# First six k tiles of the second forget unit formed in the first stage and put back later, own-row products paired in 512 columns, and w_in packed by block

## Chip, cores and metric

One Trainium2 chip, all 8 cores, one program on each. The time is the device time in microseconds of the slowest core; a comparison uses the median of several runs.

## What is computed

One layer of a hybrid decoder. Both head groups read `h` through one input projection, and one output projection follows.

```python
h = (_layernorm_noaffine(x) * (1.0 + scale[:, None]) + shift[:, None]).astype(x.dtype)
proj = h @ w_in[l]
rq, rk, rv, rg, hq, hf, hi, hg = jnp.split(proj, SPLIT_POINTS, axis=-1)
...
ret = _rmsnorm(ret).reshape(B, T, RET_WIDTH) * jax.nn.silu(rg.astype(jnp.float32))
...
hgo = _hgrn2(hq.reshape(B, T, HG_HEADS, HG_DK), hf.reshape(B, T, HG_HEADS, HG_DK),
             hi.reshape(B, T, HG_HEADS, HG_DV), lb)
...
mixed = jnp.concatenate([ret, hgo], axis=-1).astype(x.dtype)
y = mixed @ w_out[l]
z = ALPHA * x + gate[:, None] * y
x = (_layernorm_noaffine(z) * ln_w[l] + ln_b[l]).astype(x.dtype)
```

`x` is 1024 x 2048 float32, `w_in` 2048 x 7168. `scale`, `shift` and `gate` are products of a vector `c` with `w_ada`. The forget gates `hf` of a head run through `log` and cumulative sums; keys, queries and values of that head then meet in scores and a state.

## The kernel before

Each core owns 128 of the 1024 rows, and its rows are put last (tile 7). What a head needs of all rows (forget gates, keys, values) each core forms for all 8 row tiles; what only its own rows need (queries, gates) it forms for its own tile. Every product is exact to about fp32: each operand is split into a high and a low fp32r part, and three matmuls are made (`PARTS`, high x high, high x low, low x high). Contraction runs over 16 tiles of 128 (`k`), two of which form a step `kp` (`STEPS = 8`).

**The ring.** Weights come in steps of 256 KB (128 partitions x 512 words: two k tiles of 256 columns) through a ring of 8 slots. `RING_STEPS` is their order; a load into a slot waits until the step eight places earlier was used. SyncE issues the loads in order (`ring_load`, L607), ScalarE copies the high part (`w_hi`, L1117), VectorE makes the low part (`w_lo`, L1566; GpSimd for the steps "early" and some of w_out), TensorE waits for that. `SPLITS_AT` fixes in which step of the program ScalarE and VectorE split which ring steps: those up to eight places ahead. All engines are strictly in order, and the chains of the heads are written between the splits (`chains`, L1372 on ScalarE, L1839 on VectorE).

**First stage.** The 32 blocks of `w_mod` (1 MB each) stream through 7 buffers: 4 of their own (`ada_in`) and 3 freed buffers of `x` (`ada_buffers`). VectorE multiplies each with the condition vector (`mod_column`, two per k), ScalarE forms row block k of `h` and its high part, VectorE the low part (`low_h`). As soon as tile k of `h` is there, TensorE makes 12 matmuls of 512 columns for the forget gates of head pair 0 (`first_forget`, L781, PSUM banks `main`) and 21 matmuls of 256 columns for the values of head pair 0 over the 7 foreign tiles (`early_values`, L799, banks own, sc0, sc1, aux).

**Units.** After this come the units of `UNIT`: "hq" 0 and "hv" 0 (own rows, 8 steps of 6 matmuls of 256 columns each), then "hf" 1, "hi" 1, "hf" 2, "hi" 2, "hf" 3, "hi" 3, "rk" 0, "rk" 1 and the rest. A step of unit "hf" 1 is `all_step` (L753: 24 matmuls of 512 columns into the four `main` banks), `own_step` (L818: hq of pair 1), another `own_step` for the step kind "also" (hg of pair 0) and a load of w_gate, which VectorE sums (`gate_add`, L1595). Jobs beside a step (`SIDE_JOBS`) turn and combine what the chains of head pair 0 have made: `qturn`, four `kturn`, `scores0`, `scores1`, `hg_state`, `hg_o`.

**The chain of head pair 0.** ScalarE: `forget_exps` (L1286), two `Ln`, one `Exp`, `forget_keys` (L1304). VectorE: `running_decay` and `cumulate_logs` (L1760, L1768), `level_args` (L1787). GpSimd: `decay_keys` (L2093). ScalarE: `level_exps` (L1330), `copy_hq` (L1323). GpSimd: `level_products` (L2107). Only then can TensorE make `scores0`. VectorE reads the turned keys (`copy_keys`, L1775) and the scores (`select_scores`, L1799). ScalarE reads the own-row bank (`read_own`, L1162).

## Time and profile before

| | us |
|---|---|
| median of 3 runs | 869.43 (866.99 to 870.19) |
| the profiled execution, its own time | 875.86 |
| span of its slowest core (core 6) | 874.0 |
| spans of the 8 cores | 864.1 to 874.0 |

| engine | busy us | share |
|---|---|---|
| TensorE matmul | 802.8 | 92% |
| TensorE weight load | 732.3 | 84% |
| VectorE | 544.6 | 62% |
| ScalarE | 393.7 | 45% |
| GpSimd | 193.6 | 22% |

The span is the time from the first to the last instruction of a core; the execution's own time has 1.9 us more around it. A row of the timeline gives start, duration, engine, line, operation and operands; in brackets the idle time before it and who ended it. In the chain of waits each piece is start, duration and what the end hung on. Matmuls are pipelined, so a single one's duration is longer than the distance from one start to the next; a chain piece over many matmuls shows the distance.

### The profile page before, as it was taken

The page shows a single profiled execution, that of the slowest core. Times are in us where ns is not written, and L with a number is a line of the kernel's source. Part 1 is how long each engine was busy: PE and PEld are TensorE (multiplying, and loading weights), DVE is VectorE, ACT ScalarE, POOL GpSimd, SP SyncE. Part 2 cuts the span into 40 slices and gives each one's busy share as a digit, 9 for nine tenths or more (in the row PEclk, how much of TensorE's full clock was granted, in tenths as well). Part 3 has the DMA queues.
Part 4 walks back from the last instruction along what each step waited for, and adds up shares of the span by engine and source line. Part 5 has one row for each costly group of instructions (what it writes and reads, how often), then busy time and mean ns, then how long its engine had stood idle before and what let it go on. Part 6 is the DMA issues. An engine that isn't in the chain of part 4 may idle for free.

```text
span 874.0 us, 13192 instructions; the slowest of 8 cores (864.1 to 874.0 us)
## 1 busy us (share of the span) xinstructions
PE 802.8 (92%) x5201; PEld 732.3 (84%) x5201; DVE 544.6 (62%) x821; ACT 393.7 (45%) x660; POOL 193.6 (22%) x207
## 2 busy tenths in 40 slices
PE   2659887799999999999999999999999999999993
PEld 2648776788899988899888999999999888888882
DVE  4599988548546744337442384455648658774878
ACT  3744353673156312462224623225356555553770
POOL 3510111006002400006000051364111523320340
PEclk9968999989999999999999999999999988999888
DMA  8999998555545546544434344454466554542992
GB/s 276 333 331 335 337 326 262 147 142 128 132 117 144 124 107 132 110 127 127 105 88 134 109 116 114 109 160 123 115 185 184 152 179 151 171 128 76 283 317 94
DMA packets 99949, 149.24 MB, mean 171 GB/s; under 512 B 7448, under 2 KB 73328, under 8 KB 94384
## 3 DMA queue, kind: packets, MB, share of 16 engines
q1 hardware_dynamic: 98944, 146.99, 58.8%
q0 software_dynamic: 224, 1.31, 0.5%
q8 instruction: 41, 0.67, 0.3%
q10 hardware_dynamic: 720, 0.10, 0.1%
q14 instruction: 20, 0.16, 0.1%
HBM read 147.33 MB, written 1.05 MB: 170 GB/s over the span
## 4 chain that ended last, share of the span: by engine, by line
PE 72%; DVE 11%; DMA 7%; issue 3%; ACT 3%; POOL 2%; DVEq 1%; ACTq 0%; POOLq 0%
PE main L717 48%; PE own L717 12%; PE sc L717 7%; DMA w_raw<-w_in 4%; DVE ada_in L1548 3%; PE aux L717 3%; DVE x_in L1548 2%; DMA x_in<-w_mod 2%; POOL x_in L2002 2%; DVE h_lo L1578 1%; DMA ada_in<-w_mod 1%; DVE w_low L1569 1%; ACT lnx_t L1132 1%; ACT h_hi L1134 1%; PE sc L939 1%
## 5 line engine op out<-in xcount | busy, mean ns | idle before, releaser
L1569 DVE TENSOR_TENSOR w_low<-w_raw,w_high 128x512 fp32r<-128x512 f32 x229 | 168.2, 761 | 167.6 <-ACT w_high L1124 167.2
L1124 ACT ACTIVATE w_high<-w_raw 128x512 fp32r<-128x512 f32 x242 | 148.8, 629 | 249.6 <-DMA w_raw<-w_in 246.9
L717 PE MATMUL main<-w_high,h_hi 128*128 128x256 f32 x640 | 183.1, 286 | 2.6 <-DVE w_low L1569 1.8
L717 PE MATMUL main<-w_high,h_lo 128*128 128x256 f32 x640 | 181.4, 283 | 0.0
L717 PE MATMUL main<-w_low,h_hi 128*128 128x256 f32 x640 | 181.4, 283 | 0.0
L717 PE MATMUL main<-h_hi,w_high 128*128 128x512 f32 x256 | 104.7, 409 | 27.1 <-DVE h_lo L1578 27.0
L717 PEld LDWEIGHTS main<-w_high,h_hi 128*128 128x128 f32 x640 | 123.2, 192 | 3.1 <-DVE w_low L1569 3.1
L717 PEld LDWEIGHTS main<-w_low,h_hi 128*128 128x128 f32 x640 | 123.2, 193 | 0.0
L717 PEld LDWEIGHTS main<-w_high,h_lo 128*128 128x128 f32 x640 | 123.2, 192 | 0.0
L717 PE MATMUL main<-h_hi,w_low 128*128 128x512 f32 x256 | 102.0, 398 | 0.0
L717 PE MATMUL main<-h_lo,w_high 128*128 128x512 f32 x256 | 102.0, 398 | 0.0
L717 PEld LDWEIGHTS main<-h_hi,w_high 128*128 128x128 f32 x256 | 49.8, 195 | 38.7 <-issue 29.6
L717 PE MATMUL own<-w_high,h_hi 128*128 128x256 f32 x240 | 69.4, 289 | 4.5 <-DVE w_low L1569 4.5
L2102 POOL COPY k_own<-g_k 128x128 f32<-128x128 f32 x8 | 4.4, 545 | 297.4 <-DVE g_s L1765 297.4
L717 PE MATMUL own<-w_high,h_lo 128*128 128x256 f32 x240 | 69.1, 288 | 0.0
L717 PE MATMUL own<-w_low,h_hi 128*128 128x256 f32 x240 | 69.0, 288 | 0.0
L717 PEld LDWEIGHTS main<-h_hi,w_low 128*128 128x128 f32 x256 | 49.4, 193 | 10.9
L717 PEld LDWEIGHTS main<-h_lo,w_high 128*128 128x128 f32 x256 | 49.8, 194 | 9.1
L1606 DVE SCALAR_TENSOR_TENSOR gate_acc<-w_raw,vecs,gate_acc 128x512 f32<-128x512 f32 x60 | 54.3, 905 | 1.4 <-DMA w_raw<-w_gate 0.3
L717 PEld LDWEIGHTS own<-w_high,h_hi 128*128 128x128 f32 x240 | 47.0, 196 | 7.0 <-DVE w_low L1569 5.4
L1548 DVE CUSTOM_DVE_ANT_0 ada_in<-ada_in,cond_bc,smalls_t 128x2048 f32<-128x2048 f32 x21 | 51.1, 2442 | 2.5 <-DMA ada_in<-w_mod 2.5
L717 PEld LDWEIGHTS own<-w_low,h_hi 128*128 128x128 f32 x240 | 47.2, 196 | 1.6
(339 smaller groups left out, 1618.9 us busy)
## 6 DMA issues: line engine op xcount, KB each, us to landing
w_raw<-w_in SPq DMA_DIRECT2D x224, 256.0 KB, 4.4
ada_in<-w_mod SPq DMA_DIRECT2D x21, 1024.0 KB, 18.8
w_raw<-w_gate SPq DMA_DIRECT2D x64, 256.0 KB, 4.5
x_in<-w_mod SPq DMA_DIRECT2D x11, 1024.0 KB, 16.9
ew_raw<-w_out SPq DMA_DIRECT2D x33, 256.0 KB, 7.9
x_in<-x SPq DMA_DIRECT2D x8, 1024.0 KB, 17.9
x_raw<-x SPq DMA_DIRECT2D x16, 448.0 KB, 3.9
w_raw<-w_out SPq DMA_DIRECT2D x18, 256.0 KB, 9.4
```

The costliest lines, as they stand in the source:

```text
L717: return nc.tensor.matmul(*a, skip_group_check=True, **k)
L939: last = nc.tensor.transpose(bank[:, i * P:(i + 1) * P], k_dec_of(n)[:, part // 2, t * P:(t + 1) * P], ident[:])
L1124: fn(high_of(step), raw_of(step), ACT.Copy).then_inc(w_hi_ready, 1)
L1132: fn(lnx_t[:, k, :], lnx_t[:, k, :], ACT.Identity, bias=shift_t[:, k:k + 1], scale=scale1_t[:, k:k + 1])
L1134: fn(h_hi[:, k, :], lnx_t[:, k, :], ACT.Copy).then_inc(h_made, 1)
L1548: nc.vector.tensor_tensor_reduce(out=block, in0=block, in1=cond_bc[:], scale=1.0, scalar=ada_bias[:, n % 2 * NK + k:n % 2 * NK + k + 1], o ...
L1569: tt(low_of(step), raw_of(step), high_of(step).bitcast(F32), ALU.subtract).then_inc(w_lo_ready["dve"], 1)
L1578: tt(h_lo[:, k, :], lnx_t[:, k, :], h_hi[:, k, :].bitcast(F32), ALU.subtract).then_inc(h_ready, 1)
L1606: stt(out=gate_acc[:], in0=w_raw[:, slot, :], scalar=cond[:, k:k + 1], in1=gate_acc[:], op0=ALU.mult, op1=ALU.add).then_inc(gate_used, 1)
L2002: gts(x_in[t][:], x_in[t][:], rstd_t, offset, ALU.mult, ALU.add).then_inc(x_normed, 1)
L2102: nc.gpsimd.tensor_copy(k_own[:, cc * P:(cc + 1) * P], g_k[:, cc, OWN])
```

## The change

Three things are changed together.

1. The ring steps 0 to 2 of the forget gates of unit "hf" 1 (k tiles 0 to 5) are loaded and multiplied in the first stage (`second_forget`), into the banks own, sc0, sc1 and aux. ScalarE copies the four banks to an SBUF buffer `part` at k = 6, the values of head pair 0 then take these banks (two k tiles of values per k from 6 to 11), and VectorE writes `part` into the four `main` banks once head pair 0's gates were read (`place_part`). `part` lies where `ada_in0` was, which is used for blocks 0 to 11 only: six buffers remain.
2. Unit "hv" 0 is gone: its product is paired with that of "hq" 0. Where a unit has two own-row products ("hq" 0, "hf" 1, "rk" 0, "rk" 1), one matmul of 512 columns makes both (`pair_step`), each on one k tile. Steps 3, 4 and 5 of the forget gates of "hf" 1 run in unit "hq" 0 before its steps 2, 4 and 6, steps 6 and 7 in unit "hf" 1 at its steps 3 and 7. Chains and side jobs of head pair 0 are placed earlier.
3. `w_in` is rearranged outside the kernel into blocks of 128 x 512 words, so that a ring load reads 2 KB rows; the values of the first stage are still read in rows of 1 KB.

```diff
-UNIT.append(("hv", 0, None, C_HI))
...
+ALSO[UNIT_NO["hq", 0]] = C_HI
...
+H1 = UNIT_NO["hf", 1]
+PART_STEPS = 3
+PART_AT = {(UNIT_NO["hq", 0], 2): 3, (UNIT_NO["hq", 0], 4): 4, (UNIT_NO["hq", 0], 6): 5, (H1, 3): 6, (H1, 7): 7}
...
+for _kp in range(STEPS):
+    FRONT_RING.append([("all", 0, _kp)])
+    if _kp < PART_STEPS:
+        FRONT_RING[-1].append(("all", H1, _kp))
+    elif _kp < 2 * PART_STEPS:
+        FRONT_RING[-1] += [("early", 0, 2 * (_kp - PART_STEPS) + i) for i in range(2)]
+    else:
+        FRONT_RING[-1].append(("early", 0, _kp))
+EARLY_AT = {NK // 2 - 2 + i: [2 * i, 2 * i + 1] for i in range(2 * PART_STEPS)}
+EARLY_AT.update({k: [k] for k in range(4 * PART_STEPS, NK)})
...
+    last = {0: 4 * PART_STEPS - 1, **{b: BLOCKS for b in range(1, ABUFS)},
+            **{ABUFS + i: 2 * (2 * t) + 1 for i, t in enumerate(FREED_X)}}
+    order = []
     for n in range(BLOCKS):
+        used = {b: max((m for m in range(n) if order[m] == b), default=b - BLOCKS) for b in last if n <= last[b]}
+        order.append(min(used, key=used.get))
...
-        (0, 1, ("qturn",)), (0, 3, ("kturn0", "kturn1")), (0, 4, ("kturn2", "kturn3")),
-        (0, 5, ("scores0",)), (0, 6, ("scores1", "hg_state")), (0, 7, ("hg_o",)), (1, 4, ("mix",))):
+        (0, 1, ("qturn", "kturn0", "kturn1")), (0, 2, ("kturn2", "kturn3")),
+        (0, 3, ("scores0",)), (0, 5, ("scores1", "hg_state")), (0, 7, ("hg_o",)), (1, 4, ("mix",))):
...
+                elif (u, kp) == (H1, PART_STEPS):
+                    pe.wait_ge(part_placed, b + 1)
...
+        def second_forget(k):
...
+            for b, bank in enumerate((own, sc0, sc1, aux)):
...
+                for i, (wp, hp) in enumerate(PARTS):
+                    last = mm(bank[:, :], w_part[wp][:, slot, at:at + P], h_part[hp][:, k, b % 2 * 512:(b % 2 + 1) * 512],
+                              start=(k == 0 and i == 0), stop=(k == 2 * PART_STEPS - 1 and i == 2))
...
+        def pair_step(kind, u, kp):
...
+            earlier = OWN_NO[OWN_NAME["own", u]] - 1
+            if k == 0 and earlier:
+                pe.wait_ge(own_read, earlier)
+            elif k == 0:
+                pe.wait_ge(early_read, 1)
+            for i, (hp, wp) in enumerate(PARTS):
+                last = mm(own[:, :], h_part[hp][:, k, OWN], w_part[wp][:, slot, :],
+                          start=(k == 0 and i == 0), stop=(k == NK - 1 and i == 2))
+            last.then_inc(own_done if k == NK - 1 else w_used, 1)
...
         for k in range(NK):
             first_forget(k)
-            early_values(k)
+            if k < 2 * PART_STEPS:
+                second_forget(k)
+            for early in EARLY_AT.get(k, ()):
+                early_values(early)
...
+                if k == 2 * PART_STEPS:
+                    for b, bank in enumerate((own, sc0, sc1, aux)):
+                        act.wait_ge(part_done, b + 1)
+                        fn(part[:, b, :], bank[:], ACT.Copy).then_inc(part_read, 1)
...
+        def place_part():
+            for b in range(4):
+                dve.wait_ge(bank_read[b], ALL_NO[0])
+                nc.vector.tensor_copy(main[:, b, :], part[:, b, :]).then_inc(part_placed, 1)
...
             if kind == "hq":
                 if n == 0:
                     read_early()
-            elif (kind, i) == ("hf", 1):
-                if n == 1:
+                    place_part()
+                elif n == 4:
                     running_decay(0)
                     cumulate_logs(0)
-                elif n == 2:
+            elif (kind, i) == ("hf", 1):
+                if n == 0:
                     level_args(0)
```

On ScalarE, from the two logarithms of head pair 0 to the exponentials of its levels, before (`w_high` are the splits of ring steps, `g_s` and `g_k` the gate buffers, `q_raw` and `v_buf` the own-row products read, `lev` the levels):

```order
L1380 ACTIVATE g_s<-g_s,ones 128x2048
L1124 ACTIVATE w_high<-w_raw 128x512 x4
L1383 ACTIVATE g_k<-g_k,ones 128x2048
L1124 ACTIVATE w_high<-w_raw 128x512 x3
L1386 ACTIVATE g_s<-g_s 128x2048
L1124 ACTIVATE w_high<-w_raw 128x512
L1168 ACTIVATE q_raw<-own 128x256
L1168 ACTIVATE v_buf<-own 128x256
L1307 ACTIVATE g_k<-g_k,vecs 128x1024 x2
```

and in the change:

```order
L1476 ACTIVATE g_s<-g_s,ones 128x2048
L1477 ACTIVATE g_k<-g_k,ones 128x2048
L1217 ACTIVATE w_high<-w_raw 128x512 x4
L1480 ACTIVATE g_s<-g_s 128x2048
L1217 ACTIVATE w_high<-w_raw 128x512 x2
L1404 ACTIVATE g_k<-g_k,vecs 128x1024 x2
L1411 ACTIVATE b_own<-g_s,vecs 128x128 x2
L1416 ACTIVATE g_s<-g_s,vecs 128x896 x2
L1217 ACTIVATE w_high<-w_raw 128x512 x11
L1265 ACTIVATE q_raw<-own 128x256
L1265 ACTIVATE v_buf<-own 128x256
L1217 ACTIVATE w_high<-w_raw 128x512 x4
```

The keys now stand ahead of the read of the own-row bank, and eleven splits lie between them; the last two of the eleven are steps of the second pair of unit "hf" 1.

On VectorE, from the last operation of `level_args` on, before (`k_tok` are the copies of turned keys, `gate_acc` a gate step):

```order
L1796 TENSOR_TENSOR lev<-b_own 128x128
L1606 SCALAR_TENSOR_TENSOR gate_acc<-w_raw,vecs,gate_acc 128x512
L1569 TENSOR_TENSOR w_low<-w_raw,w_high 128x512 x3
L1783 TENSOR_TENSOR k_tok<-sc,core_t 128x512
L1783 TENSOR_TENSOR k_tok<-sc,core_t 128x384
```

and in the change:

```order
L1895 TENSOR_TENSOR lev<-b_own 128x128
L1697 TENSOR_SCALAR gate_acc<-w_raw,vecs 128x512
L1663 TENSOR_TENSOR w_low<-w_raw,w_high 128x512 x2
L1700 SCALAR_TENSOR_TENSOR gate_acc<-w_raw,vecs,gate_acc 128x512
L1663 TENSOR_TENSOR w_low<-w_raw,w_high 128x512 x2
L1882 TENSOR_TENSOR k_tok<-sc,core_t 128x512
L1882 TENSOR_TENSOR k_tok<-sc,core_t 128x384
```

The level arguments and the copy of the first keys have moved together into the first two steps of unit "hf" 1, with two gate steps and two pairs of splits between them; before, they stood at its steps 2 and 3, beside steps of 24 matmuls each.

## Rows read from the trace of the kernel before

**Rows 1.** Waits of TensorE, 54 to 161 us: total, times, longest
```profile
PE main L717 <- DVE h_lo L1578: 27.0, 13, 11.9
```
**Rows 2.** Windows: stretch, its length, busy time by engine, granted clock, DMA share, GB/s
```profile
94.00:127.00 33.00, 27.48 (x165) 24.13 (x165) 30.90 (x28) 13.98 (x14) 4.58 (x2) 1.00 1.01 332
...
170.00:175.00 5.00, 2.57 (x19) 2.35 (x18) 1.59 (x3) 2.57 (x3) 0.00 (x0) 0.95 0.97 249
175.00:180.00 5.00, 4.19 (x19) 3.84 (x18) 2.50 (x4) 5.00 (x8) 0.00 (x0) 0.50 0.83 190
...
830.00:850.00 20.00, 20.00 (x80) 16.60 (x79) 14.99 (x19) 14.32 (x26) 8.51 (x6) 0.81 1.00 311
```
**Rows 3.** Timeline of VectorE in the first stage: blocks 16 and 31 of w_mod
```profile
99.92 2.35 DVE L1548 CUSTOM_DVE_ANT_0 ada_in<-ada_in,cond_bc,smalls_t 128x2048 f32<-128x2048 f32 x1
...
149.13 2.35 DVE L1548 CUSTOM_DVE_ANT_0 ada_in<-ada_in,cond_bc,smalls_t 128x2048 f32<-128x2048 f32 x1 [0.45 <-DMA ada_in<-w_mod]
```
**Rows 4.** The page, DMA issues: size, median us to landing
```profile
ada_in<-w_mod SPq DMA_DIRECT2D x21, 1024.0 KB, 18.8
```
**Rows 5.** Chain of waits, end of the first stage to end of unit "hf" 1
```profile
155.31 3.00 PE main L717 x12
...
160.82 3.96 PE own L717 x33
...
176.89 2.93 PE own L717 x12
179.82 6.24 PE main L717 x24
...
210.35 0.76 PE sc L939 x7
...
234.66 2.02 PE sc L717 x16
236.68 3.13 PE aux L717 x28
239.80 5.49 PE main L717 x24
245.30 1.43 PE own L717 x12
246.73 0.89 PE sc L717 x8
```
**Rows 6.** Timeline of ScalarE: a split, keys, end of forget_keys, level exponentials
```profile
163.88 0.63 ACT L1124 ACTIVATE w_high<-w_raw 128x512 fp32r<-128x512 f32 x1 [2.20 <-DMA w_raw<-w_in]
...
184.73 2.19 ACT L1307 ACTIVATE g_k<-g_k,vecs 128x1024 f32<-128x1024 f32 x2
...
187.78 2.15 ACT L1319 ACTIVATE g_s<-g_s,vecs 128x896 f32<-128x896 f32 x2
...
208.45 1.69 ACT L1335 ACTIVATE lev<-lev 128x1792 f32<-128x1792 f32 x1
```
**Rows 7.** Timeline of VectorE: scan, first of 14 level arguments, keys, score selection
```profile
194.24 3.93 DVE L1765 TENSOR_TENSOR_SCAN g_s<-g_s,ones 128x896 f32<-128x896 f32 x2
...
205.18 0.28 DVE L1795 TENSOR_TENSOR lev<-b_own 128x128 f32<-128x128 f32 x1
...
210.83 1.16 DVE L1783 TENSOR_TENSOR k_tok<-sc,core_t 128x512 f32<-128x512 f32 x2 [0.27 <-PE sc L939]
...
228.50 2.20 DVE L1811 COPY_PREDICATED hg_at<-masks,sc 128x128 f32<-128x128 uint8 x6
```
**Rows 8.** Timeline of GpSimd: first and last of decay_keys, of level_products
```profile
198.23 0.34 POOL L2102 COPY k_own<-g_k 128x128 f32<-128x128 f32 x1 [53.51 <-DVE g_s L1765]
...
202.15 2.56 POOL L2104 TENSOR_TENSOR k_dec_first<-g_k,g_s 128x895 f32<-128x895 f32 x1
...
210.28 0.60 POOL L2115 TENSOR_TENSOR lev<-lev,k_own 128x128 f32<-128x128 f32 x1 [5.58 <-ACT lev L1335]
...
218.33 0.73 POOL L2117 TENSOR_TENSOR qe<-qe,g_q 128x256 f32<-128x256 f32 x1
```

More of the change, by code:

```diff
@@ L90 @@
 OWN_NO = {name: n + 1 for n, name in enumerate(OWN_AT)}
+DONE_NO = {}
+for _name, (_which, _u) in OWN_AT.items():
+    DONE_NO[_name] = max(DONE_NO.values(), default=0) + (_which == "own")
 OWN_NAME = {at: name for name, at in OWN_AT.items()}
@@ L98, with all_step_at @@
 GATE_TWICE = [(UNIT_NO["hi", 1], _kp) for _kp in range(6)] + [(UNIT_NO["hf", 2], _kp) for _kp in (2, 3)]
-RING_STEPS, GATE_AT = [], {}
+def all_step_at(u, kp):
+    if u == H1 or (u, kp) in PART_AT:
+        return (H1, PART_AT[u, kp]) if (u, kp) in PART_AT else None
+    return (u, kp) if UNIT[u][2] is not None else None
+FRONT_RING = []
+for _kp in range(STEPS):
[8 more added lines that the diff above has]
+EARLY_AT.update({k: [k] for k in range(4 * PART_STEPS, NK)})
+RING_STEPS, GATE_AT, RING_FIRST = [step for steps in FRONT_RING for step in steps], {}, {}
+FRONT_STEPS = len(RING_STEPS)
 for _u, (_kind, _i, _all, _own) in enumerate(UNIT):
-    if _u == LAST_OWN:
+    if _u in (0, LAST_OWN):
         continue
@@ L135, with packed_w_in @@
 Z_AFTER = [len(OUT_ORDER) - 9 + 4 * nb for nb in range(3)]
+PACKED, PACK_AT = [], {}
+for _u in ALSO:
+    PACKED += [("pair", UNIT[_u][3], ALSO[_u], k) for k in range(NK)]
+_paired = [col for _u in ALSO for col in (UNIT[_u][3], ALSO[_u])]
+for _col in range(0, 7168, W):
+    if _col not in _paired and not C_RV <= _col < C_RG:
+        PACKED += [("two", _col, None, kp) for kp in range(STEPS)]
+for _col in (C_RV, C_RV + 2 * RET_DV):
+    PACKED += [("wide", _col, None, k) for k in range(NK)]
+for _i, (_form, _col, _also, _n) in enumerate(PACKED):
+    PACK_AT[_col, _n] = _i
+def packed_w_in(w_in):
+    tiles = w_in.reshape(NK, P, -1)
+    blocks = []
+    for form, col, also, n in PACKED:
+        if form == "pair":
+            blocks.append(np.concatenate([tiles[n, :, col:col + W], tiles[n, :, also:also + W]], 1))
+        elif form == "two":
+            blocks.append(np.concatenate([tiles[2 * n, :, col:col + W], tiles[2 * n + 1, :, col:col + W]], 1))
+        else:
+            blocks.append(tiles[n, :, col:col + 2 * W])
+    return np.stack(blocks)
 AT_STEP = [(u, n) for u, (kind, _, _, _) in enumerate(UNIT) for n in range(NK if kind == "g" else STEPS)]
[L138 removed]
+START_SPLITS = FRONT_STEPS + 6
 def ada_buffers():
[L144 removed]
+    last = {0: 4 * PART_STEPS - 1, **{b: BLOCKS for b in range(1, ABUFS)},
+            **{ABUFS + i: 2 * (2 * t) + 1 for i, t in enumerate(FREED_X)}}
+    order = []
     for n in range(BLOCKS):
[L146 to L155 removed]
+        used = {b: max((m for m in range(n) if order[m] == b), default=b - BLOCKS) for b in last if n <= last[b]}
+        order.append(min(used, key=used.get))
     return order
@@ L178, in splits_at @@
             continue
-        first = min(RING_NO[step] for step in RING_STEPS if step[0] != "gate" and step[1:] == (u, n))
-        upto = max(done, first + AHEAD + 1)
+        upto = max(done, RING_FIRST[u, n] + AHEAD + 1)
         at[u, n] += [step for step in RING_STEPS[done:upto] if step[0] != "gate"]
@@ L212 @@
 _rg2 = [("own", LAST_OWN - 1, _kp) for _kp in range(STEPS)]
-for _step in ([step for step in RING_STEPS if step not in _rg2] + _rg2[:STEPS // 2] + LATE_OWN[:XE_SLOTS]
+_released = [step for steps in FRONT_RING for step in (steps if len(steps) < 3 else (steps[1], steps[0], steps[2]))]
+for _step in (_released + [step for step in RING_STEPS[FRONT_STEPS:] if step not in _rg2] + _rg2[:STEPS // 2] + LATE_OWN[:XE_SLOTS]
               + _rg2[STEPS // 2:] + LATE_OWN[XE_SLOTS:] + [("out", 0, j) for j in range(len(OUT_ORDER))]):
@@ L217 @@
         _ends_bank = (_kind == "out" and OUT_ORDER[_n][0] == K_ORDER[-1]
-                      or _kind in ("all", "early", "own", "also") and _n == STEPS - 1)
+                      or _kind in ("all", "early", "also") and _n == STEPS - 1
+                      or _kind == "own" and _u not in ALSO and _n == STEPS - 1
+                      or _step == ("all", H1, PART_STEPS - 1))
         USED_NO[_step] = None if _ends_bank or _kind in ("wa", "wb") else 1 + sum(v is not None for v in USED_NO.values())
@@ L461, in hymba_layer @@
     smalls = place("smalls", A0 + (ABUFS + 1) * 8 * KB, [P, P])[0]
+    part = place("part", A0, [P, 4, 512])[0]
     k_of = (v_buf, k_late)
@@ L638, in ring_load @@
                     sp.wait_ge(w_used, USED_NO[before])
+                elif before == ("all", H1, PART_STEPS - 1):
+                    sp.wait_ge(part_done, 4)
                 elif b_kind == "all":
@@ L678, in _ @@
                 sp.dma_start(masks[:], masks_dram).then_inc(tables_in, 16)
-            for step in RING_STEPS[2 * j:2 * j + 2]:
+            for step in FRONT_RING[j]:
                 ring_load(step)
@@ L682, in _ @@
                 ada(n)
-        for step in RING_STEPS[NK:]:
+        for step in RING_STEPS[FRONT_STEPS:]:
             if step == ("own", UNIT_NO["rg", 2], 0):
@@ L1127, in _ @@
         for j in range(NK // 2):
-            for step in RING_STEPS[2 * j:2 * j + 2]:
+            for step in FRONT_RING[j]:
                 w_hi(step)
```

114 lines of the change are left out of this document (57 added, 57 removed).

## The prediction

> **What bounds the kernel now.** I read the page first: TensorE is busy 92% of the span, so the end is set by TensorE's work and by its few waits. The chain of waits then shows where those waits are. Three stretches matter.
>
> The first stage (54 to 161 us) does not belong to TensorE. It waits 27.0 us there for the low part of `h`, 11.9 us of it before the first product, so 15.1 us inside the stage [rows 1]. DMA is at share 1.01 and 332 GB/s and VectorE is busy 31 of 33 us from 94 to 127 us [rows 2]. Blocks 16 to 31 of w_mod are used from 99.9 to 149.1 us, 3.28 us each [rows 3].
>
> Units "hq" 0 and "hv" 0 run from 160.82 to 179.82 us [rows 5]. Their 96 matmuls need 96 x 0.119 = 11.4 us (12 of them take 1.43 us [rows 5]), so 7.6 us are lost: waits for loads, with DMA at share 0.97 and only 249 GB/s [rows 2], and then a granted clock of 0.50, the lower of its two levels (1.2 of 2.4 GHz) [rows 2], at which 12 matmuls take 2.93 us [rows 5].
>
> Unit "hf" 1 runs from 179.82 to 247.6 us [rows 5] without a wait of note; everything else on the chip hides beside steps of 24 matmuls.
>
> **What the change does to TensorE's work.** A matmul of 512 columns costs 5.49 / 24 = 0.229 us [rows 5].
> - 72 of them (3 steps of 24) leave this stretch for the first stage: 16.5 us.
> - An own-row pair costs 0.229 instead of 2 x 0.119 = 0.238 us. Four units have 48 pairs: 0.45 us each, 1.8 us in all, half of it here.
> - Unit "hq" 0 now holds 48 pairs and 72 matmuls of steps 3 to 5: 120 x 0.229 = 27.4 us. Unit "hf" 1 holds 48 pairs and 48 matmuls of steps 6 and 7, 22.0 us, and the same side jobs: 0.25 us for `qturn`, 2 x 0.76 for the keys, 2 x 2.02 for the scores, 3.13 for the state, 0.89 for the output [rows 5], 9.8 us. Together 59.2 us, where now 86.8 us pass (160.82 to 247.62 us). If nothing had to be waited for, 27.6 us would go: 16.5 moved, 0.9 paired, 7.6 of lost time in "hq" and "hv", 2.6 from slower stretches in "hf" 1 (one step of 24 takes 6.24 us there [rows 5]).
>
> The loss in "hq" and "hv" goes because 19 loads now face 27.4 us of matmuls, 1.44 us each, and a load of 256 KB needs 0.84 us at 311 GB/s.
>
> What takes its place is the chain of head pair 0. It had 87 us; now it has 59. I follow it from the end of the first stage (time 0), each engine in its order:
> - ScalarE reads the gates by 0.5, makes both logarithms (2 us each), six splits and the exponential, then the keys: `forget_keys` takes 184.73 to 189.93 = 5.2 us [rows 6] and ends at 15.3. A load takes 3.1 us from the freeing of its slot to its split (160.8 to 163.88 [rows 5, 6]), so no split of "hq" 0 is late: the tightest, step 5 of hq, is ready at 16.2 and needed at 17.8. VectorE's four copies of `part` end by 3.6, each before its bank is needed (first at 2.7): I cost them at nothing, hidden by the four pair steps ahead; without these they would cost their 0.7 us each.
> - VectorE scans at its step 4, 19.1 to 23.0 (3.9 us [rows 7]); GpSimd multiplies the keys in 6.5 us (198.2 to 204.7 [rows 8]), until 29.5.
> - **First wait.** Unit "hf" 1 starts at 27.4 with pairs, into the own-row bank, which ScalarE must have read. In its order two splits stand ahead of that read, for ring steps freed at 24.7 and 25.4, so split by 29.2; the two reads end at 29.8: 2.4 us. Before, 24 matmuls into `main` came first and hid this read.
> - VectorE makes the level arguments (2.9 us for 14 operations [rows 7]) from 29.9 to 32.9, and behind them a gate step and the splits that pairs 4 and 5 wait for: 0.5 us.
> - **Second wait.** `kturn2` needs the bank of `kturn0` copied. That copy stands behind a split whose slot holds gate step 0, used at 33.4: loaded 36.6, split 38.0, copies (1.16 us [rows 7]) until 39.2; TensorE stands from 35.5: 3.3 us.
> - **Third wait.** ScalarE's level exponentials stand behind the same split: until 39.8. GpSimd's `level_products` takes 8.8 us (210.28 to 219.06 [rows 8]), until 48.6. TensorE, after step 6 of the gates and two pairs, is at `scores0` at 46.4: 2.2 us.
> - **Fourth wait.** A split for pair 11 stands on VectorE behind the selection of scores (2.9 us, of which 2.20 for six operations [rows 7]) and a gate step: 2.2 us. After this, work covers the rest.
>
> New waits: 2.4 + 0.5 + 3.3 + 2.2 + 2.2 = 10.6 us, so the stretch takes 69.8 instead of 86.8 us: 17.0 us less. Bounds: 4 us, if the loads come 1 us earlier and the second and third waits melt; 17 us, if each load takes 4.4 us (the page's median for w_in) and each hand-over 0.3 us more. With waits inside a stretch of small pieces, the clock may fall again as at 175 us: 0 to 4 us, I take 1.5, the one group of 12 at the lower level.
>
> **The first stage.** 72 matmuls (16.5 us) go into 15.1 us of waits, so it must grow by 1.4 us at least. Tiles 6 to 11 of `h` now carry 12 matmuls of 512 and 42 of 256 columns, 2.7 + 5.0 = 7.8 us, against a pace of some 6.6 us (two blocks of 3.28 us [rows 3]); tiles 12 to 15 carry 5.3 us again. From 94 us on, 6 x 7.8 + 4 x 5.3 = 68 us give 162, against 160.8. The three more low parts on VectorE (0.65 us each) before tile 6 are weighed up by the same number fewer on GpSimd, whose work slows VectorE's blocks. At the other end, blocks 23 to 27 of w_mod are issued five blocks ahead and 28 to 31 four, where it was seven or six (31: four), and one ring load now holds SyncE's queue, and the blocks behind it, until tile 7 was used. A block takes 18.8 us to land [rows 4]. That is a queue at full DMA share and shrinks with fewer in flight; if it did not, 5 x 0.48 + 3 x 1.42 = 6.7 us would be lost (18.8 / 5 and 18.8 / 4 against 3.28). I take 2 us for the stage; bounds 1 and 7.
>
> The ring loads of this stage: before 16 of 1.05 us (256 KB at 249 GB/s, rows of 1 KB); after 11 of 0.84 us (at 311 GB/s, rows of 2 KB, share 1.00 [rows 2]) and 8 of 1.05: 17.6 instead of 16.8 us, which I count in the 2 us. The Trainium skill (DMA: Bandwidth & Descriptors, Specifications) says that transfers run at line rate from 512 B on. By that rule both row lengths would be equally fast, three more loads would cost 3.2 instead of 0.8 us, and the forecast would be 2.4 us later. The trace speaks against it: 249 GB/s at share 0.97 for 1 KB rows, 311 at 1.00 for 2 KB rows [rows 2].
>
> For the pairs, the Trainium skill (TensorE: Matmul & The Clock Gate, Back-to-back issue gap) gives an isolated distance of N / 2.4 + 2.5 ns. An estimate from that page is 2.6 ns a pair, 0.5 us over 192 pairs instead of 1.8. This trace's distances, 0.119 and 0.229 us [rows 5], give 9 ns.
>
> **Sum.** -17.0 + 1.5 + 2.0 - 0.9 (pairs of "rk" 0 and 1) = -14.4 us. The profiled execution took 875.86 us, 0.7% over the median of 869.43; its profile after should be near 861.5, and the median near **855 us**.
>
> **The rivals.**
> - *The chain arrives in time.* The waits come to 4 us and the clock holds: -23.6 + 1 to 2 - 0.9 = about -23, **847 us**. For it: ScalarE and VectorE are busy only 45 and 62% of the span. Against: the waits above come from order, not from load.
> - *Stage and waits both at their far ends.* Waits 17, clock 2, stage 6: -10.6 + 2 + 6 - 0.9 = -3.5, **866 us**. For it: every step of "hf" 1 but two is now shorter than the time of a load.
> - *The moved work is not hidden.* If the added 16.5 us lengthen the first stage in full, +14.5 on my sum: **869 us**, no change. It needs the waits of [rows 1] to be filled already; they are not, unless the granted clock falls in the stage.
> - *Slower: the clock stays down in "hf" 1.* At 170 to 175 us TensorE was busy 2.57 of 5 us and was granted 0.50 in the next 5 [rows 2]. With the waits above "hf" 1 is busy 32 of 42 us. If it ran at the lower level throughout, its 31.8 us of work would double: 855 - 1.5 + 31.8 = **885 us**. It decides from 16 us of work at that level on, where it outweighs the gain. Against: at 94 to 127 us, busy 27.5 of 33 us, the clock stood at 1.00 [rows 2], and it rose again as soon as steps of 24 came at 179.8, of which "hf" 1 keeps two.
>
> **How the numbers follow.** A difference of 0.5% (4.3 us) is what a measurement can tell. My forecast 0.64 (849 to 861), the first rival 0.16, the second 0.08 (half of it inside 0.5%), the third 0.07, the fourth 0.05. Faster: 0.64 + 0.16 + 0.04 = 0.84; within 0.5%: 0.04 + 0.07 = 0.11; slower: 0.05. Range: from the first rival to the second, 846 to 866, which leaves out the outer part of these two (0.08) and the other two (0.12).
>
> **What would show it.** In the profile after: the end of the first stage at 162 to 164 us; no wait for w_in in "hq" 0 and its end 27 to 28 us later; then four waits of TensorE, for `read_own` on ScalarE, `k_tok` on VectorE, `lev` on GpSimd and `w_low` on VectorE, 2 to 3 us each; unit "hf" 1 ending near 232 us; the granted clock below 1.0 somewhere after. Wrong: an end of the first stage after 166 us, or `scores0` starting over 52 or under 45 us after the end of the stage.

## The result, and the profile after

The changed kernel took 866.23 us, median of 8 runs (865.78 to 867.35), the kernel before 870.1 us beside it (8 runs, 866.99 to 871.7): ratio 0.9961, 95% interval 0.9948 to 0.9975. That is 3.9 us less, where the prediction had 14.4 less and 855 us: 0.2 us outside its range, and inside the 0.5% that it called no change.

The profiled execution took 866.21 us, with a span of 864.4 us on core 2. Windows of that core (length, busy time by engine, granted clock, DMA share, GB/s):

```profile
85.00:94.00 9.00, 9.00 (x36) 7.49 (x35) 8.83 (x7) 5.82 (x9) 4.58 (x2) 0.81 0.98 342
94.00:127.00 33.00, 31.76 (x197) 29.17 (x197) 32.66 (x28) 13.71 (x18) 9.17 (x4) 0.86 1.01 327
127.00:161.00 34.00, 34.00 (x210) 31.50 (x209) 30.38 (x28) 16.30 (x19) 3.91 (x2) 0.86 0.76 237
161.00:165.00 4.00, 4.00 (x29) 3.75 (x28) 0.86 (x3) 0.72 (x2) 0.00 (x0) 1.00 0.03 10
175.00:190.00 15.00, 15.00 (x59) 12.47 (x58) 7.70 (x11) 11.21 (x15) 0.00 (x0) 0.82 0.50 134
205.00:210.00 5.00, 1.86 (x9) 1.05 (x6) 2.09 (x4) 1.11 (x2) 0.00 (x0) 1.00 0.85 240
210.00:215.00 5.00, 3.47 (x12) 3.09 (x13) 4.55 (x8) 3.87 (x7) 2.61 (x4) 0.52 0.59 186
215.00:220.00 5.00, 5.00 (x19) 3.96 (x19) 2.88 (x5) 0.63 (x1) 5.00 (x10) 0.80 0.00 1
```

TensorE's waits on core 2 from 54 to 262 us (total, times, longest):

```profile
PE main L774 <- DVE h_lo L1672: 7.4, 2, 6.2
PE sc L1028 <- DVE k_tok L1882: 4.7, 1, 4.7
PE own L774 <- ACT v_buf L1265: 2.5, 1, 2.5
PE own L774 <- DVE w_low L1663: 2.2, 1, 2.2
```

The timeline of TensorE on core 2: the first product with tile 6 of `h`, the last of the first stage and the first of "hq" 0, the three waits of unit "hf" 1, matmuls at two distances, and the first product of the unit behind it:

```profile
96.01 0.52 PE L774 MATMUL main<-h_hi,w_high 128*128 128x512 f32 x1 [1.24 <-DVE h_lo L1672]
...
169.10 0.28 PE L774 MATMUL aux<-w_high,h_lo 128*128 128x256 f32 x1
169.22 0.40 PE L774 MATMUL own<-w_high,h_hi 128*128 128x512 f32 x1
...
201.27 0.47 PE L774 MATMUL own<-w_high,h_hi 128*128 128x512 f32 x1 [2.54 <-ACT v_buf L1265]
...
211.53 1.76 PE L1028 MATMUL sc<-ident,k_dec_first 128*128 128x128 f32 x7 [4.67 <-DVE k_tok L1882]
...
214.79 0.63 PE L774 MATMUL main<-h_lo,w_high 128*128 128x512 f32 x1
215.22 0.63 PE L774 MATMUL main<-h_hi,w_low 128*128 128x512 f32 x1
...
219.50 0.39 PE L774 MATMUL main<-h_hi,w_low 128*128 128x512 f32 x1
219.73 0.39 PE L774 MATMUL main<-h_hi,w_high 128*128 128x512 f32 x1
...
228.20 0.50 PE L774 MATMUL own<-w_high,h_hi 128*128 128x512 f32 x1 [2.19 <-DVE w_low L1663]
...
243.15 0.36 PE L774 MATMUL main<-w_high,h_hi 128*128 128x256 f32 x1
```

What to see: the waits inside the first stage, 15.1 us before [rows 1], are down to 7.4 - 6.2 = 1.2 us: the last one ends at 96.0, and from there TensorE has no idle time until the stage ends, at 169.2. The work has filled the waits as meant. But the granted clock is 0.81 at 85 to 94 us and 0.86 from 94 to 161 us, and the stage ends 8 us later than on this core before (161.0). Then "hq" 0 runs without a wait for a load, 29.5 us (169.2 to 201.27 - 2.54 = 198.7), with a clock of 0.82 from 175 to 190 us. In "hf" 1 come three waits, 9.4 us, and behind the longest of them (1.86 of 5 us busy) the clock is 0.52 for a stretch, near the lower of its two levels: at 215 us two matmuls lie 0.43 us apart, at 219.5 us 0.23. The unit ends at 243.2.

To compare kernels I cut each core's profile at three points, and take means over the cores: A, from the end of the low part of tile 0 of `h` to the end of the first stage; B, from there to the end of "hf" 1; C, from there to the end of the span. The start of the span, up to A, belongs to none of them; it took 54.0 to 56.5 us in all the kernels here. Some executions on other chips had cores at a lower clock over their whole length; the ratios leave out the most disturbed of these, and for A, B and C "full clock" means the cores whose mean granted clock was 0.972 or more.

```
kernel (k tiles moved)          cores, mean clock    A      B      C
before, first chip              8, 0.955           104.8   85.2   623.9
after, first chip               8, 0.954           113.3   72.6   618.3
before, chip 15                 8, 0.982           105.7   82.4   617.3
after, chip 15, full clock      6, 0.979           109.0   72.0   615.2
after, chip 15, cores 0 and 1   2, 0.947           116.6   77.6   615.3
```

On the first chip the change lost 8.5 us in A and won 12.6 in B. The rows of C there can't be set against each other: the profiled execution of before took 875.86 us, 5.8 more than the median, and most of that excess is in C (the other before has 617.3).

### The profile page after: what moved, and what is told of

It reads as the page before. It is cut to its first block and busy times, and to the rows that moved or that the text cites. A ratio compares the mean times of both kernels' runs of the same rounds, so it can differ in the third digit from the quotient of the medians.

```text
span 864.4 us, 12813 instructions; the slowest of 8 cores (854.8 to 864.4 us)
## 1 busy us (share of the span) xinstructions
PE 804.3 (93%) x5009; PEld 725.8 (84%) x5009; DVE 552.4 (64%) x825; ACT 393.9 (46%) x664; POOL 200.3 (23%) x207
## 2 busy tenths in 40 slices
DMA packets 75372, 149.22 MB, mean 173 GB/s; under 512 B 7448, under 2 KB 24176, under 8 KB 69808
## 5 line engine op out<-in xcount | busy, mean ns | idle before, releaser
L1663 DVE TENSOR_TENSOR w_low<-w_raw,w_high 128x512 fp32r<-128x512 f32 x229 | 177.2, 807 | 172.0 <-ACT w_high L1217 171.3
L774 PE MATMUL main<-h_hi,w_high 128*128 128x512 f32 x232 | 95.5, 411 | 7.4 <-DVE h_lo L1672 7.4
L774 PE MATMUL main<-h_lo,w_high 128*128 128x512 f32 x232 | 94.2, 406 | 0.0
L774 PE MATMUL main<-h_hi,w_low 128*128 128x512 f32 x232 | 94.1, 406 | 0.0
L774 PE MATMUL own<-w_high,h_hi 128*128 128x256 f32 (+1 forms) x176 | 58.1, 330 | 4.7 <-ACT v_buf L1265 2.5
L774 PE MATMUL own<-w_low,h_hi 128*128 128x256 f32 (+1 forms) x176 | 57.7, 328 | 0.0
L774 PE MATMUL own<-w_high,h_lo 128*128 128x256 f32 (+1 forms) x176 | 57.5, 327 | 0.0
L774 PEld LDWEIGHTS main<-h_lo,w_high 128*128 128x128 f32 x232 | 46.1, 199 | 8.7
L2222 POOL TENSOR_TENSOR w_low<-w_raw,w_high 128x512 fp32r<-128x512 f32 x13 | 25.1, 1944 | 101.3 <-ACT w_high L1217 101.3
L2191 POOL TENSOR_TENSOR x_raw<-x_raw,stats 128x896 f32<-128x896 f32 x15 | 28.9, 1924 | 72.7 <-DMA x_raw<-x 72.7
## 6 DMA issues: line engine op xcount, KB each, us to landing
ada_in<-w_mod SPq DMA_DIRECT2D x20, 1024.0 KB, 12.8
```

The source lines that it names most:

```text
L774: return nc.tensor.matmul(*a, skip_group_check=True, **k)
L1663: tt(low_of(step), raw_of(step), high_of(step).bitcast(F32), ALU.subtract).then_inc(w_lo_ready["dve"], 1)
L2191: tt(rows, rows, x_mean[:, 0:NPRE].unsqueeze(2).broadcast_to([P, NPRE, P]), ALU.subtract).then_inc(x_centred, 1)
L2222: tt(low_of(step), raw_of(step), high_of(step).bitcast(F32), ALU.subtract).then_inc(w_lo_ready["pool"], 1)
```

## Experiments

**The same two kernels on another chip.** Nothing is edited.

Expected of the changed kernel: 

> The changed kernel as it is, on the chip on which the four variants ran, beside a profile of the kernel before. If the granted clock is what took most of the gain (the changed kernel's first stage was full from 96 us on at 0.81 to 0.86, the variants on this chip at 1.00): the clock at 95:155 us is 0.98 or more, the first stage ends at 96 + 68 = 164 us (168.3 as mean of the cores in the first profile), the first main block of hf1 ends near 236, and the time is 858 to 861 us, 7 to 9 below the kernel before instead of 4. If the first stage is held by something else than TensorE and its clock (the landing of h or of w_mod), it ends at 168 again at a clock of 1.00, and the time is 865 or more.

Expected of the kernel before: 

> The kernel before, looked at once on the same chip, for its stages. Its first stage has TensorE idle for 15 us of waits until 94 us, so every theory lets it end near 161 us. Clock theory: the granted clock at 65:155 us is 1.00 here, and the stage is not shorter than 160.8 by more than 1 us, as its waits took up a lower clock before. Both theories: the end of the first main block of hf1 near 244 to 246 us, the time within 2 us of 867.3.

Ratio 0.9908 (0.9874 to 0.9941). Where all eight cores had the full clock, the changed kernel took 856.5 to 860.3 us (5 runs, median 858.1) and the kernel before 865.5 to 870.8 (14 runs, median 867.7): 9.6 us less, not 3.9. This chip, 15, is not the one of the four variants that the first expectation speaks of. Those ran on chip 3 (before there: 867.3 us); they are the first kernel of the next part, the one with 1 KB rows, the reordered one and the one with four tiles. The changed kernel did not run there, so they are set against it by their ratios, or against the kernel with 1 KB rows.

Better still, one execution on chip 15 holds both cases. Cores of the changed kernel:

```profile
core 0: 866.5 us, clock 0.950
core 1: 861.2 us, clock 0.944
core 2: 845.9 us, clock 0.981
...
core 5: 848.5 us, clock 0.981
```

Windows of core 0:

```profile
94.00:127.00 33.00, 31.65 (x190) 29.33 (x190) 32.67 (x28) 13.75 (x17) 9.15 (x4) 0.81 1.00 327
127.00:155.00 28.00, 28.00 (x175) 26.28 (x174) 25.58 (x22) 12.79 (x14) 3.88 (x2) 0.81 0.83 280
190.00:247.00 57.00, 49.06 (x218) 40.09 (x217) 37.32 (x69) 18.70 (x33) 15.69 (x21) 0.82 0.49 148
```

and of core 5:

```profile
94.00:127.00 33.00, 32.84 (x224) 30.59 (x225) 32.64 (x26) 14.26 (x16) 9.21 (x4) 1.00 1.01 331
127.00:155.00 28.00, 28.00 (x187) 25.84 (x186) 25.20 (x23) 12.88 (x15) 6.83 (x2) 1.00 0.81 270
190.00:247.00 57.00, 49.14 (x283) 43.03 (x284) 35.01 (x75) 22.42 (x39) 10.44 (x16) 0.91 0.49 151
```

The first product with tile 6 of `h`, two neighbours in the stage and the first matmul behind it, core 0:

```profile
95.58 0.52 PE L774 MATMUL main<-h_hi,w_high 128*128 128x512 f32 x1 [1.35 <-DVE h_lo L1672]
...
161.46 0.43 PE L774 MATMUL main<-h_hi,w_low 128*128 128x512 f32 x1
161.72 0.43 PE L774 MATMUL main<-h_hi,w_high 128*128 128x512 f32 x1
...
172.06 0.44 PE L774 MATMUL own<-w_high,h_hi 128*128 128x512 f32 x1
```

and core 5:

```profile
94.16 0.47 PE L774 MATMUL main<-h_hi,w_high 128*128 128x512 f32 x1 [2.68 <-DVE h_lo L1672]
...
161.97 0.40 PE L774 MATMUL own<-w_high,h_hi 128*128 128x512 f32 x1
```

The same program, chip and moment, DMA share and VectorE's busy time alike; only the clock differs. From tile 6 on the stage takes 67.8 us at 1.00 (core 5) and 76.5 at 0.81 (core 0). The first chip lies between: 73.2 us at 0.86. My 68 us was the work at full clock, to 0.2 us. The expectation of stage end 164 and "hf" 1's end 236 held on the full-clock cores (163.0 and 235.0), and the kernel before ended its stage at 161.7. Its clock at 65 to 155 us was 0.95 to 0.98 here, not the 1.00 expected.

A third chip: 

> The changed kernel, one more chip. Rule from the runs so far: the first stage ends 67.8 us after h tile 6 where the granted clock is 1.00, 73 to 77 us after it where it is 0.81 to 0.86. If this chip grants 0.98 or more there: 0.988 to 0.991 of before. If it grants 0.81 to 0.87: 0.995 to 0.998 of before. A stage end that does not follow the clock of its own core would overturn this.

Ratio 0.9775 (0.971 to 0.9841), more than expected, but of the 19 runs of before there only four had the full clock on both dies, so the ratio flatters the change. Over the dies at full clock the mean span was 852.9 us for the changed kernel and 865.5 for before. A was 108.9 and B 72.6: the stage again followed its clock.

**Is it TensorE's work that ends the stage?** Two kernels take work out of it, on either side of the wait for tile 6. First, two thirds of the moved products in k tiles 0 to 5, 48 matmuls (the output lacks the low parts' share of them):

```diff
-                for i, (wp, hp) in enumerate(PARTS):
+                for i, (wp, hp) in enumerate(PARTS[:1]):
```

> Leaves out 48 of the 72 moved matmuls of the first stage (the two corrections of high x low in k tiles 0 to 5 of the second forget unit); loads, splits, copies and order stay. Theory A (TensorE fills the first stage at a granted clock of 0.81, so its work sets the stage's end): 48 x 0.276 = 13 us less work, of which 6 to 7 us shorten the stage until the last tile of h (157 us) sets its end at 162 to 163 instead of 169 us; time 6 to 7 us below the change, about 860. Theory B (the stage is late because of the ring, the w_mod buffers or VectorE's three more low parts): the end stays at 168 to 170 us, time within 1 us of the change. Theory C (both): the end at 165 or so.

```profile
95.81 0.77 PE L774 MATMUL main<-h_hi,w_high 128*128 128x512 f32 x1 [4.52 <-DVE h_lo L1672]
```

That row is TensorE's, on core 1. Ratio 0.9924 (0.9895 to 0.9953), A 110.5 over all eight cores: no gain (the kernel with 1 KB rows has 0.9911 and 108.9 on this chip). The 11 us of work taken out came back as waits, the last of them 4.52 us before tile 6, which starts at 95.8 as ever. A is even 1.6 us longer: behind these waits the granted clock from 94 to 127 us was 0.90 or 0.91 on every core, against 0.95 to 1.00 in the kernel with 1 KB rows. None of the three theories fits as it stands: all start from the first chip's stage end of 169 us, where this chip has 164.2 with the work and 166.0 without. The whole work before tile 6 is free as long as it ends by 96 us. Second, the third of the early values' three products in k tiles 0 to 11, 84 matmuls, made at k 6 to 11 (the output lacks that correction, which is the one with the low part of `h`, not of w as the expectation has it):

```diff
-                    for i, (hp, wp) in enumerate(PARTS):
+                    for i, (hp, wp) in enumerate(PARTS[:2] if k < 12 else PARTS):
```

> Leaves out 84 of the early values' matmuls, the product with the low part of w in k tiles 0 to 11, all of them formed in the first stage from h tile 6 on (so the output lacks a correction term). Theory that TensorE's own work sets the stage's end once h tile 6 is there (start near 96 us, then no waits): the stage ends earlier by the work left out until h tile 15 bounds it, near 156 + 5 = 161 to 162.5 us instead of 164, and the time falls by 1.5 to 3 us against the changed kernel. Theory that the landing of w_mod or VectorE's splits set the end: 164 us as before, no gain. Leaving out 48 matmuls ahead of h tile 6 did not move the end, so this is the same cut on the other side of that wait.

Ratio 0.9883 (0.985 to 0.9916) and A 107.0 against 109.0 on the same chip: 2.0 us earlier, and 5.6 us behind tile 15 of `h` (101.4 after tile 0), so that tile is now the bound. At full clock the filled stage is 2 us past what VectorE and the loads allow. The tile itself also comes later in the changed kernel, 101.9 us after tile 0 instead of 100.0 (chip 15), so of the 3.3 us by which A grew at full clock 1.9 are not TensorE's. VectorE has more to do before it: from 56 to 158 us its low parts of the weights kept it busy for 14.6 us on core 5, where the kernel before has 10.5. Every further loss of clock falls on the end in full.

**The rows of w_in.** Packed blocks, but each load again in rows of 1 KB:

```diff
-            blocks.append(np.concatenate([tiles[2 * n, :, col:col + W], tiles[2 * n + 1, :, col:col + W]], 1))
+            blocks.append(np.concatenate([tiles[2 * n, :, col:col + W], tiles[2 * n + 1, :, col:col + W]], 0))
```

> The change with ring loads of w_in in rows of 1 KB again (same bytes, same order). If packing matters as forecast: the stage's end 0 to 1 us later, hf 1 waits 1 to 3 us more since its loads come in bursts, DMA share of the steady stretches back from 0.45 to 0.5; time 1 to 4 us above the change. Rival (transfers are hidden everywhere): time within 1 us of the change.

Ratio 0.9911 (0.9886 to 0.9935), against 0.9908 with the packing on chip 15; A 108.9, B 72.5, against 109.0 and 72.0. Packing is worth nothing here that can be measured. The page's DMA issues say the same, with 1 KB rows:

```profile
w_raw<-w_pack SPq DMA_DIRECT2D x224, 256.0 KB, 3.8
```

and with 2 KB rows, the changed kernel on chip 15:

```profile
w_raw<-w_pack SPq DMA_DIRECT2D x224, 256.0 KB, 3.6
```

**The waits in "hf" 1.** First the reads of the own-row bank moved ahead of the splits of the step before, and the chains of "hf" 1's step 1 ahead of that step's splits on ScalarE and VectorE:

```diff
-                if n == 0:
-                    read_own(("hq", 0), q_raw[:])
-                    read_own(("hv", 0), v_buf[:, NPRE, :])
-                elif n == 1:
+                if n == 1:
...
-            if u and n == 0:
+            if (u, n) == (H1 - 1, STEPS - 1):
+                read_own(("hq", 0), q_raw[:])
+                read_own(("hv", 0), v_buf[:, NPRE, :])
+            if u and n == 0 or (u, n) == (H1, 1):
                 chains(u, n)
...
+                if (u, n) == (H1, 1):
+                    chains(u, n)
...
```

> Only the order in unit hf 1: ScalarE reads the own-row bank ahead of the last two splits of unit hq 0 and makes the level exponentials ahead of the splits of step 1; VectorE copies the first turned keys ahead of gate step 1 and its splits. Theory D (the new waits come from order, as forecast): the wait for the own-row bank falls from 2.5 to 0.5 to 1 us, the one for the copied keys from 4.7 to under 1.5 us; a wait for the step's low part of 1 us may take their place; time 4 to 5 us below the change, 861 to 862. Rival (the waits are the late loads of a starved ring, and the order only shows them elsewhere): the sum of TensorE's waits from 196 to 243 us stays within 2 us of 9.4, time within 1.5 us of the change.

Ratio 0.9863 (0.9831 to 0.9896), B 68.9 instead of 72.0 to 72.6. Waits of TensorE on core 4 from 155 to 256 us:

```profile
PE own L774 <- DVE w_low L1663: 4.1, 2, 2.2
PE sc L774 <- POOL qe L2219: 1.9, 1, 1.9
PE main L774 <- DVE w_low L1663: 1.4, 2, 0.8
PE own L774 <- ACT v_buf L1265: 0.8, 1, 0.8
```

The wait for the copied keys is gone and the own bank's is 0.8; smaller ones came behind them, 8.2 us in all on this core. So the rival's first sign, a sum within 2 us of 9.4, came true here, but its time did not: the median is 2.9 us under that of the kernel with 1 KB rows on the same chip (855.9 against 858.8). Set against that kernel over all cores, the waits between the end of the first stage and the end of "hf" 1 fell only from 9.3 to 7.4 us, where B fell by 3.6; the other half is TensorE's busy time, as its stretches at the clock of 0.50 shrank from 8.1 to 3.0 us a core. So the order paid about as much by the clock behind the waits as by the waits themselves.

Second, four k tiles moved instead of six:

```diff
-PART_STEPS = 3
+PART_STEPS = 2
-PART_AT = {(UNIT_NO["hq", 0], 2): 3, (UNIT_NO["hq", 0], 4): 4, (UNIT_NO["hq", 0], 6): 5, (H1, 3): 6, (H1, 7): 7}
+PART_AT = {(UNIT_NO["hq", 0], 2): 2, (UNIT_NO["hq", 0], 4): 3, (UNIT_NO["hq", 0], 6): 4, (H1, 0): 5, (H1, 3): 6, (H1, 7): 7}
...
```

> Two steps instead of three are formed in the first stage; steps 2, 3, 4 run in unit hq 0, steps 5, 6, 7 in unit hf 1 at its steps 0, 3 and 7. Theory A: 24 matmuls less in a filled stage, end 6 to 7 us earlier (162 to 163 us); unit hf 1 has 24 more (5.5 us) but its first waits (2.5 for the own-row bank, 4.7 for the copied keys) are mostly covered by them; from the stage's end to the end of hf 1 72 to 75 us as in the change (74); time 5 to 8 us below the change, 858 to 861. Theory B: stage end unchanged at 168 to 170, time within 2 us of the change or above it.

Ratio 0.9887 (0.9852 to 0.9922), median 857.74: A 106.2, B 74.3. The third pair of tiles moves 5.5 us, lengthens A by 2.8 and shortens B by 2.3: it is worth nothing even at full clock. Both edits together, on two chips:

> Two edits that each gained alone: parts for four k tiles instead of six, and the own row's products and the second read of them moved to where no engine waits for them. If they act on different stretches (the stage's end, and the waits in hf1) their gains add: against the changed kernel the first is worth about 2.5 us at the stage's end less one k tile-pair's matmuls in the second stage, the second some 3 to 4 us of waits; against the median of before 867.3 that gives 852 to 854 us. If the two only remove the same wait, 856 to 858 us.

> Four k tiles moved and the own row's reads and products reordered, same chip. At clock 1.00: 0.984 to 0.986 of before. At 0.81 to 0.87 in the stage the smaller filling matters: the stage ends 2 to 3 us earlier than with six tiles, 0.990 to 0.994 of before.

0.9849 (0.9821 to 0.9878), 855.34 us, A 106.5, B 70.9 on chip 15; and 0.9736 (0.9675 to 0.9796) on the third chip, where the changed kernel had 0.9775. Over the dies at full clock its mean span is 3.1 us under the changed kernel's on both chips (848.7 against 851.8, and 849.8 against 852.9). The gains add as far as intervals of 3 thousandths can tell: against the changed kernel's 0.9908 the reordering alone had 4.5 thousandths and the fewer tiles 2.1, which would give 0.9842. Of the two the reordering does the work; beside it, going from six tiles to four takes 2.5 us off A and puts 2.0 on B.

**How much of it is the moved work?** The change with two k tiles moved, and with none:

```diff
-PART_STEPS = 3
+PART_STEPS = 0
...
-                    pe.wait_ge(part_read, b + 1)
+                    pe.wait_ge(cond_placed, b + 1)
...
-                    place_part()
```

Between these lines `PART_AT` gives the steps that are no longer moved their places in "hq" 0 and "hf" 1.

> No k tile moved, same chip. On the chip with the low clock it was 5.6 us slower than before, since three waits of 8 us in hf1 came although nothing had been moved, and the kernel before has none. At clock 1.00: stretch from stage end to hf1's end 75.7 + 8.0 = 83.7 us, against 82.7 of before: 0.998 to 1.002 of before. Theory that the waits come from the earlier places of the keys and scores in hf1 and of the pairs, not from the moved work: 8 us of waits here too. Rival: at full clock they vanish and the time is 0.99 of before.

> Two k tiles moved, same chip. On the chip with the low clock its time was that of before (1.000 of it) with stage end 161.7 and 3.4, 2.2 and 0.7 us of waits in hf1. At clock 1.00 the 5.5 us moved and the 7.6 us of lost time in hq and hv should both show: 0.992 to 0.995 of before.

The ratios on the third chip are 0.9956 (0.9902 to 1.001) with none and 0.9929 (0.9889 to 0.9968) with two, blurred by the clock; over the dies at full clock the series is (A, B and C from the profiled execution of each)

```
k tiles moved              mean span, same chip     A       B       C
before                            865.5
0                                 864.0           107.8    85.7   614.1
2                                 857.5           105.8    79.9   616.4
6                                 852.9           108.9    72.6   617.0
4, with the reordering            849.8           106.9    71.7   615.6
```

Nearly all of the gain is the moved work: the pairs, the packing and the merged unit by themselves bring 1.5 us, which the interval can't tell from nothing, with B longer than the 82.4 us of before on chip 15. (With none, 0.998 to 1.002 of before and a B of 83.7 had been expected.) The first pair of tiles brings 6.5 us, the second and third together 4.6. The reason stands in the waits of the kernel without moved work, on core 1:

```profile
PE sc L1028 <- DVE k_tok L1882: 3.6, 1, 3.6
PE own L774 <- DVE w_low L1663: 2.2, 1, 2.2
PE sc L774 <- POOL qe L2216: 0.8, 1, 0.8
```

6.6 us of the waits that I had put down to a chain with 28 us less cover, in a kernel where that cover is still there. What is left of the change there are the earlier places of the keys and the scores, the pairs, the merged unit and the packing, and the packing was shown to be without effect. Which of the others makes each wait was not tried one by one. The same kernels on a fourth chip, where one die of before itself had a clock of 0.95:

> The change without its moved work: nothing of the second forget unit in the first stage, no copy of parts; pairs, packed w_in and the own unit with two products stay. Theory that the part's 72 matmuls are what brings the gain: the first stage ends at 161.5 us as before, from there to the end of the first main block of hf1 75.7 us of matmuls (59.2 + 16.5) and 5 to 7 us of waits, so near 243 us against 244.1 of before, and the time 864 to 866 us against 867.7. Rival, that the gain comes from pairing, packing and the merged units (no waits for loads in hq and hv) and the moved work only changes one wait into another: 859 to 861 us.

> The part for two k tiles only (24 matmuls of 512 columns, 5.5 us). Theory: these lie wholly in the first stage's waits (stage end 161.5), the waits behind are not yet longer: 5.0 to 5.5 us less than with no part, 859 to 861 us. The series of 6, 4, 2 and 0 tiles would then be 858, 857.7, 860 and 865: the first two tile pairs pay in full, the third pays nothing, since its 5.5 us come back as 1.5 to 2.5 us of first stage and as waits of hf1. Rival (each pair pays the same): 863 us.

> No moved work, and the own row's reads and the chains moved as in the reordered kernel. Theory that with 16.5 us more of matmuls in the stretch every chain of head pair 0 is hidden: at most 2 us less than without the order, 862 to 864 us; with six tiles moved the order gave 3 us. Rival: the order's gain does not depend on the moved work: 3 us here too, 861 to 862 us.

> The reordered kernel (six tiles moved, own row's products and reads moved) again, to set it beside the version with four tiles and the same order (855.3 us, 0.9849 of before). If TensorE's granted clock is 1.00 in the first stage here: 854.5 to 856 us. Where it is 0.81 to 0.87 the stage grows by some 5 us and the time is 860 to 862 us. The theory of the clock says that this kernel depends on it and four tiles less.

Before took 877.5 us there. All four forecasts of the time missed, as the whole chip is slower than they took it to be. With nothing moved: 883.1 us, with too few runs at a comparable clock for a ratio, but slower, so that this expectation (864 to 866 us, or its rival's 859 to 861) failed on both sides; B was 87.6, with 5.3 to 8.0 us of waits over the cores, 6.7 in the mean, inside the 5 to 7 that I had allowed. With two tiles: 877.6 us, ratio 1.0001 (0.9978 to 1.0025), where 859 to 861 or 863 had been expected. Nothing moved, but reordered: 879.2 us, 1.0004 (0.9974 to 1.0034), B 81.9, so the order is worth up to 5.7 us of B there, against my "at most 2". The waits fell by 2.2 us of it (6.7 to 4.5 in the mean). The rest is busy time: the stretches at 0.50 fell from 6.0 to 1.7 us and those at 0.81 from 16.6 to 5.2, and how much of that the order did and how much the moment is open. Six tiles with the order: 874.5 us, 0.9969 (0.9946 to 0.9993), where the very same kernel had 0.9863 on chip 3 with the full clock. Its window in the stage, core 4:

```profile
127.00:161.00 34.00, 34.00 (x208) 31.43 (x208) 28.50 (x28) 15.04 (x19) 6.00 (x2) 0.86 0.70 223
```

A is 113.8 there and 109.1 at full clock, as in the changed kernel (113.3 and 109.0): the "some 5 us" of the expectation, though its time of 860 to 862 us was missed.

## Why the prediction was wrong

- **The first stage, "I take 2 us": the step that failed.** It was 8.5 us on the first chip. The work was right (68 us forecast, 67.8 measured at full clock), and at full clock A grew by 3.3 us, near the forecast and inside its bounds. But the sum assumed the clock of 1.00 that one window of one core, 6, showed at 94 to 127 us [rows 2]. On the other seven cores of the kernel before, that stretch had 0.88 to 0.93, and the waits took it up without a trace in the time: their stages end at 159.6 to 161.6 us, core 6's at 160.7. The 15.1 us of waits [rows 1] were core 6's alone, too; the others had 7.3 to 11.3 us left to fill. Core 2 of the kernel before, its window and its waits from 54 to 161 us (11.9 of them before the first product):

```profile
94.00:127.00 33.00, 29.25 (x161) 25.55 (x161) 32.67 (x28) 13.86 (x15) 4.74 (x2) 0.88 1.01 327
PE main L717 <- DVE h_lo L1578: 19.2, 7, 11.9
```

  Once the waits are filled there is nothing to take a lower clock up: 8.5 - 3.3 = 5.2 us more, and the prediction's own sign of being wrong came, a stage end after 166 us (168.3 in the mean). I had named this ("unless the granted clock falls in the stage") and given it 0.07.
- **The starting point of the stretch, 86.8 us.** It was one core of one execution, at a clock of 0.88 and 0.95. The mean of the cores there is 85.2, and 82.4 at full clock. What the stretch took afterwards was forecast well, 71.3 (69.8 and 1.5 for the clock) against 72.6 and 72.0. So -15.5 became -12.6, and -10.4 where the clock is full.
- **The new waits.** Forecast 10.6 us in five pieces; measured 9.4 on core 2, 8.8 on core 5 of the other chip. The own-row bank 2.5 (2.4), the keys 4.7 (3.3), the last split 2.2 (2.2); scores 0 to 1.4 (2.2). Kinds and places were right; of the cause, the part "It had 87 us; now it has 59" was wrong, as the kernel without moved work has the keys' and the last split's waits too. "From order, not from load" fits the reordered kernel, where the two waits it aimed at fell or went.
- **The clock in "hf" 1.** 1.5 us allowed. The 24 matmuls at 213 us alone took 7.5 us instead of 5.5, and on core 5 of chip 15 the stretch of "hq" 0 and "hf" 1 (72.7 us) is 4.7 longer than 59.2 of work and 8.8 of waits, where I had 1.5. The rival with the low level all through did not come.
- **Loads.** No wait for w_in in "hq" 0, as said, and w_mod's blocks landed in 12.8 us instead of 18.8 [rows 4], so SyncE's held queue cost little: on chip 15 VectorE waited once for w_mod in the stage on core 3 of the changed kernel, 2.6 us, and never on core 5. But I read 249 against 311 GB/s [rows 2] as the price of 1 KB rows; the run with 1 KB rows shows none. The Trainium skill's rule (DMA: Bandwidth & Descriptors, Specifications), line rate from 512 B on, agrees with that run, and the reading of two short windows did not.
- **The rest of the program,** 0.9 us forecast for the pairs of "rk": C is 2.1 us shorter at full clock on chip 15, but the changed kernel itself has 615.2 there and 617.0 on the third chip, so this is not told from the spread between executions. The estimate of 2.6 ns a pair is 2.5 by its own formula; the sum did not use it.

At full clock the terms measured are +3.3 - 10.4 - 2.1 = -9.2 us, and the median time fell by 9.6. The mean span of the same two executions fell by 11.2 us (861.4 to 850.2): the other 2.0 lie ahead of A (56.0 against 54.0 us), where the forecast has no term and where the changed kernel itself took 54.0, 55.0 and 56.1 us on three chips. So the sum closes to some 2 us and no better. On the first chip +8.5 - 12.6 - 2.1 gives -6.2 where the medians show -3.9; the 2.3 us between are likely the clock of the profiled execution of before in B, but no clock of its other runs was recorded, so this stays open. What makes one chip, die or moment grant 0.81 to 0.87 in this stage and another 1.00 stays open too: the same program had both at once.

## What to carry to other kernels

Waits of TensorE are also a reserve against its clock: before filling them, read the granted clock of that stretch on every core and more than one execution, and price the work at the lowest. Take the length of a stretch as a mean over cores, not from the core that came out slowest, since a difference against one slow core counts its slowness as a gain. And move the last piece only if it pays: four k tiles gave what six gave, and the places of the small jobs were worth more than the third pair of tiles.
